# Moving the latents' layer-0 normalisation behind their projections

## What was changed

The eight pieces of a latent chunk are no longer multiplied by the reciprocal root, nor shifted. They are multiplied by their gain alone, four on VectorE and four on ScalarE. With x for a token, g for the gain, b for the shift, W for the weights and s for the deviation (the root of mean square plus epsilon), the old projection is ((x g) / s + b) W. The new one computes (x g) W + s (b W), which is s times the old: b W (`bm`, 1472 columns) is computed once in the prompt stage as high and low bf16 parts, and s (`stdT`) comes in by a ninth matmul. Keys, queries and latents have an RMS norm of their own behind the projection, which takes s out again; its epsilon is scaled by the variance (`varT`) with one more matmul in each sum. The rotary key is multiplied by 1/s, and the values, whose tokens lie on partitions, by a reciprocal gathered with small matmuls. The statistics of chunks 2 to 5 are computed during `latent_kv` of the chunk before. The values get one product more for each 128 tokens (deviation times `bm`) and a 2-column product each, and ScalarE copies them in three parts instead of one. In `latent_q` the compressed query is projected first and its up-products are put between. Banks are handed out by the ring.

```diff
+        def sums_pe(g, n, var=None):
             room(g.h)
+            if var is not None:
+                T.wait_ge(x_var.sem, var + 1)
+                T.matmul(banks[g.h.b][:, 0:n], epsw[:, {64: 0, 256: 1, 384: 2}[round(1 / g.inv)], :], varT[var % 2][:, 0:n],
+                         start=True, stop=False)
...
+        BM = [[(wkv, 0, 512, 0, 0)], [(wkv, 512, 576, 0, 512), (wq, 0, 448, 64, 576)], [(wq, 448, 896, 0, 1024)]]
+        def bm_pe(i):                      # in p_tensor, between keys_b(3) and the values' products
+            room(hbm[i])
+            T.wait_ge(bm_sh.sem, 2)
+            for w, c0, c1, o, to in BM[i]:
+                for kc in range(8):
+                    ins = T.matmul(banks[hbm[i].b][0:2, o:o + c1 - c0], sh2[:, kc, :], w[:, kc, c0:c1], start=(kc == 0), stop=(kc == 7))
+            ins.then_inc(bm_mm.sem, bm_mm.one())
+        def bm_dve(i):                     # in p_vector, between the Kbp and the Vbp copies
...
+            V.tensor_copy(bm[0:2, a:b], four).then_inc(own_dve.sem, own_dve.one())
+            V.tensor_tensor(bm[32:34, a:b], four, bm[0:2, a:b], ALU.subtract).then_inc(bm_done.sem, bm_done.one())
+            V.tensor_copy(bm[64:66, a:b], bm[0:2, a:b]).then_inc(bm_sh.sem, bm_sh.one())
...
+        def stat_act(S, done=None):
...
+            A.activation(lnv[:, 0:n], banks[S.h.b][:, 0:n], AF.Ln, bias=epsb[:, 0:1], scale=1.0 / 1024).then_inc(S.h.empty, 1)
+            A.activation(std[:, 0:n], lnv[:, 0:n], AF.Exp, scale=0.5).then_inc(x_std.sem, x_std.one())
+            A.activation(varT[S.b][:, 0:n], lnv[:, 0:n], AF.Exp, scale=1.0).then_inc(x_var.sem, x_var.one())
+            A.activation(rsx[S.b][64:96, 0:n], lnv[64:96, 0:n], AF.Exp, scale=-0.5).then_inc(x_rs.sem, x_rs.one())
+        def stat_dve(S):
...
+            V.tensor_copy(t[:, 0:n], std[:, 0:n]).then_inc(x_hi.sem, x_hi.one())
+            V.tensor_tensor(t[64:128, 0:n], std[64:128, 0:n], t[64:128, 0:n], ALU.subtract).then_inc(x_lo.sem, x_lo.one())
...
+        def xt_dve(ci, c):
+            V.tensor_scalar(xt_to(ci)[:, c, :], SX[ci].x(c), gm[0][0][:, c, 1:2], None, ALU.mult).then_inc(x_dve.sem, x_dve.one())
+        def xt_act(ci, c):
+            A.activation(xt_to(ci)[:, c, :], SX[ci].x(c), AF.Copy, scale=gm[0][0][:, c, 1:2]).then_inc(x_act.sem, x_act.one())
...
             def lin(h, w, c0, rows):
                 room(h)
                 for kc in range(8):
-                    T.wait_ge(n_out.sem, N.out0 + kc + 1)
-                    ins = T.matmul(banks[h.b][0:rows, 0:n], w[:, kc, c0:c0 + rows], hsrc[:, kc, hoff:hoff + n], ...)
+                    T.wait_ge((x_dve, x_act)[kc % 2].sem, 4 * ci + kc // 2 + 1)
+                    T.matmul(banks[h.b][0:rows, 0:n], w[:, kc, c0:c0 + rows], src[:, kc, :], start=(kc == 0), stop=False)
+                T.wait_ge(x_lo.sem, ci + 1)
+                T.matmul(banks[h.b][0:rows, 0:n], bm[:, o:o + rows], stdT[ci % 2][:, 0:n], start=False, stop=True).then_inc(h.full, 1)
...
             def kv_tensor():               # latent_kv
                 lin(hk, wkv, 0, 128)
                 lin(h0, wkv, 256, 128)
                 lin(h1, wkv, 384, 128)
-                sums_pe(tk.g, n)
+                if stats:
+                    stat_pe(N)             # the next chunk's sum of squares
+                sums_pe(tk.g, n, ci)
                 lin(hpe, wkv, 512, 64)
                 swap_pe(tk, n)
+                sums_pe(gc, n, ci)
...
-                sums_pe(gc, n)
-                if NM is not None:
-                    norm_sums_pe(NM)
             def kv_scalar():
                 square_act(tk.g, 0, n)
                 gain_act(tk, cst("gk"), n)
                 square_act(gc, 0, n)
+                if N is not None:
+                    xt_act(nxt, 1)
                 square_act(gc, 1, n)
-                app.act(acts[0])
-                rstd_act(tk.g, n)
-                app.act(acts[1])
...
+                if N is not None:
+                    xt_act(nxt, 3)
+                rstd_act(tk.g, n, zerob)
+                if stats:
+                    stat_act(N)
+                rstd_act(gc, n, zerob)
+                if N is not None:
+                    xt_act(nxt, 5)
+                    xt_act(nxt, 7)
+                A.wait_ge(x_tok.sem, ci + 1)
+                for i in range(nt):        # values, one copy for each 128 tokens, scaled by the token's reciprocal
+                    ins = A.activation(Va[:, vt[i], :]..., AF.Copy, scale=rtok[S.b][:, 2 * i:2 * i + 1])
             def kv_vector():
-                app.dve(dves[0])
+                if N is not None:
+                    xt_dve(nxt, 0)
+                    xt_dve(nxt, 2)
                 turn_dve(tk, KaT[:, a:kb], tb, n, nk)
-                app.dve(dves[1])
+                if stats:
+                    stat_dve(N)
...
+                if N is not None:
+                    xt_dve(nxt, 4)
+                    xt_dve(nxt, 6)
+                V.reciprocal(rtok[S.b][:, 0:2 * nt], banks[hv.b][:, 384:384 + 2 * nt]).then_inc(x_tok.sem, x_tok.one())
...
             def q_tensor():                # latent_q
-                for m in range(4):
-                    lin(tq[m].h, wq, m * 128, 128)
-                    if m >= 1:
-                        sums_pe(tq[m - 1].g, n)
-                        swap_pe(tq[m - 1], n)
-                lin(hx[0], wq, 512, 128)
-                sums_pe(tq[3].g, n)
-                swap_pe(tq[3], n)
-                lin(hx[1], wq, 640, 128)
-                lin(hx[2], wq, 768, 128)
-                sums_pe(gx, n)
-                norm_sums_pe(NM)
-                T.wait_ge(hx[2].empty, hx[2].done)
-                (up-products of both halves)
+                for i in range(3):
+                    lin(hx[i], wq, 512 + 128 * i, 128)
+                lin(tq[0].h, wq, 0, 128)
+                sums_pe(gx, n, ci)
+                for m in range(1, 4):
+                    lin(tq[m].h, wq, m * 128, 128)
+                    sums_pe(tq[m - 1].g, n, ci)
+                    swap_pe(tq[m - 1], n)
+                T.wait_ge(hx[2].empty, hx[2].done)
+                ups(0)
+                sums_pe(tq[3].g, n, ci)
+                swap_pe(tq[3], n)
+                ups(1)
```

More of the change, by code:

```diff
@@ L395, in build_program @@
         V.memset(blkb[64:128, 64:128], 1.0).then_inc(made.sem, made.one())
+        for e in (T, A):
+            e.wait_ge(made.sem, 5)
         A.wait_ge(ld_const.sem, 16)
@@ L406, in build_program @@
         sqr = [mem.alloc("sqr%d" % i, [512], BF16) for i in range(4)]
-        rs = [mem.alloc("rs%d" % i, [512], F32) for i in range(3)]
+        rs = [mem.alloc("rs0", [512], F32)]
+        bm = mem.alloc("bm", [1472], BF16)
+        epsw = mem.alloc("epsw", [3, 128], BF16)
+        sel = mem.alloc("sel", [2], BF16)
+        sh2 = mem.alloc("sh2", [8, 2], BF16)
+        rtok = [mem.alloc("rtok%d" % i, [6], F32) for i in range(2)]
         tm = [mem.alloc("tm%d" % i, [512], F32) for i in range(3)]
@@ L553, in sums_pe, with rstd_act @@
                 T.wait_ge(r_sq.sem, i + 1)
-                T.matmul(banks[g.h.b][:, 0:n], g.ones[:], sqt[i % 4][:, 0:n], start=(q == 0), stop=(q == len(g.tiles) - 1)
+                T.matmul(banks[g.h.b][:, 0:n], g.ones[:], sqt[i % 4][:, 0:n], start=(q == 0 and var is None),
+                         stop=(q == len(g.tiles) - 1)
                          ).then_inc(r_mm.sem, r_mm.one())
-        def rstd_act(g, n):
+        def rstd_act(g, n, bias=epsb):
             r = rst[g.j % 3]
@@ L588, in build_program @@
         G.dma_start(out=woute[:], in_=d_woute).then_inc(ld_woe.sem, ld_woe.dma())
+        V.memset(bm[:], 0.0).then_inc(made.sem, made.one())
+        V.memset(epsw[:], 0.0).then_inc(made.sem, made.one())
+        V.memset(sel[:], 0.0).then_inc(made.sem, made.one())
+        V.memset(zerob[:], 0.0).then_inc(made.sem, made.one())
+        V.wait_ge(made.sem, 9)
+        for i, count in enumerate((64, 256, 384)):
+            V.memset(epsw[0:1, i, :], count * EPS).then_inc(made.sem, made.one())
+        for r in (0, 64):
+            V.memset(sel[r:r + 1, :], 1.0).then_inc(made.sem, made.one())
         NP = Norm(lambda c: xTp[:, c, :], TP)
@@ L638, in build_program @@
         hkb += [hold(ring(), readers=2) for m in range(2)]
-        for _ in range(6):
+        hbm = [hold(ring(), by=bm_done, at=i + 1, told=False) for i in range(3)]
+        for _ in range(3):
             ring()
@@ L771, in p_vector @@
                 V.tensor_copy(Kbp[0:64, 2 * m + 1, :], banks[hkb[m].b][64:128, :]).then_inc(hkb[m].empty, 1)
+            for i in range(3):
+                bm_dve(i)
             for t in range(4):
@@ L1217, in build_program, with __init__, stat_pe @@
             mod_dve(k, banks[5][:, 4 * (k - 8):4 * (k - 8) + 4])
-        NW = []
+        SX = []
+        class Stat:
+            def __init__(self, i, x, n):
+                self.i, self.x, self.n, self.b = i, x, n, i % 2
+                SX.append(self)
+        def stat_pe(S):
```

(142 more changed lines are left out.)

184 lines of the change are left out of this document (87 added, 97 removed).

## The computation

```python
def rmsnorm(x, g):
    y = x * rsqrt(mean(x * x, axis=-1, keepdims=True) + NORM_EPS)      # 1e-6
    return y * g

h = rmsnorm(x, W['g_mix_norm'][l]) * (1 + sc1) + sh1                   # sc1, sh1 from the conditioning
q_a, k_a, v_a, cq, ckv, kpe = split(h @ w_in, SPLIT_E)                 # 512, 128, 128, 384, 256, 32 columns
q_a = rmsnorm(q_a.reshape(B, T, 8, 64), g_qn)                          # per head
k_a = rmsnorm(k_a.reshape(B, T, 2, 64), g_kn)
q_b = rmsnorm(cq, g_cq) @ w_uq
ckv = rmsnorm(ckv, g_ckv)
# rotary turns of q_a, k_a, the last 32 of each head of q_b, and kpe; then attention
```

## Where the time went without the edit

| | before |
|---|---|
| median of 3 runs, us | 1322.53 (1321.71 to 1436.36) |
| the profiled execution's own time, us | 1320.36 |
| span of its slowest core, us (8 cores: 1313.6 to 1319.3) | 1319.3 |
| TensorE busy | 1159.0 us (88%) |
| VectorE busy | 724.2 us (55%) |
| ScalarE busy | 763.9 us (58%) |
| GpSimd busy | 144.6 us (11%) |

### Profiler output for the unedited kernel

One profiled execution on the slowest core, in us unless ns is written; L12 is line 12 of the kernel. 1 busy time (PEld: TensorE's weight loads), 2 busy tenths in 40 slices (PEclk: granted clock), 3 DMA queues, 4 the chain that ended last, 5 costly groups with the idle time before them and its releaser, 6 DMA issues.

```text
span 1319.3 us, 26335 instructions; the slowest of 8 cores (1313.6 to 1319.3 us)
## 1 busy us (share of the span) xinstructions
PE 1159.0 (88%) x8348; PEld 736.3 (56%) x8348; DVE 724.2 (55%) x1312; ACT 763.9 (58%) x1242; POOL 144.6 (11%) x219
## 2 busy tenths in 40 slices
PE   2677878689999999999999999997678998998997
PEld 1234444346888888545555555465344554647886
DVE  0358466655355433486666611367566888436743
ACT  2466556559999999473434411367576666434431
POOL 2040203220001000000000001000001222101100
PEclk9987998789999999999999999999889999999999
DMA  9992502124543953455333063360203555808811
GB/s 177 178 206 36 121 25 97 56 54 93 97 75 72 161 93 54 69 96 96 63 65 64 11 115 67 63 113 1 44 1 58 94 94 96 146 0 177 148 29 65
DMA packets 33360, 111.32 MB, mean 84 GB/s; under 512 B 5200, under 2 KB 12272, under 8 KB 32080
## 3 DMA queue, kind: packets, MB, share of 16 engines
q0 software_dynamic: 22752, 86.30, 39.8%
q1 hardware_dynamic: 10064, 22.94, 5.8%
q10 hardware_dynamic: 416, 0.40, 0.1%
HBM read 188.43 MB, written 5.85 MB: 147 GB/s over the span
## 4 chain that ended last, share of the span: by engine, by line
PE 73%; DVE 10%; issue 7%; ACT 6%; DMA 3%; POOL 1%; DVEq 0%; ACTq 0%; POOLq 0%
PE ps L1907 18%; PE ps L1984 12%; PE ps L1121 8%; PE ps L1109 8%; PE ps L2308 5%; PE ps L1303 3%; PE ps L1392 3%; DMA w<-w_mod 3%; PE ps L968 2%; PE ps L956 2%; PE ps L652 2%; DVE tm L481 1%; PE ps L447 1%; PE ps L2084 1%; PE ps L2148 1%
## 5 line engine op out<-in xcount | busy, mean ns | idle before, releaser
L1154 ACT ACTIVATE pt<-ps 128x1024 bf16<-128x1024 f32 x240 | 221.8, 1117 | 9.6 <-PE ps L1109 8.9
L1907 PE MATMUL ps<-h2s,wup 128*128 128x385 bf16 (+3 forms) x1408 | 199.0, 302 | 5.6 <-DMA wup<-w_up_r 2.6
L1907 PEld LDWEIGHTS ps<-h2s,wup 128*128 128x128 bf16 x1408 | 137.6, 98 | 66.0 <-issue 7.5
L1920 ACT ACTIVATE ct<-ps,consts 128x384 f32<-128x384 f32 (+2 forms) x110 | 71.2, 649 | 137.9 <-PE ps L1907 101.9
L1004 ACT ACTIVATE pt<-ps 128x518 bf16<-128x518 f32 (+5 forms) x160 | 86.8, 567 | 39.8 <-PE ps L968 37.3
L1945 DVE SCALAR_TENSOR_TENSOR ct<-ps,consts,ct 128x258 f32<-128x258 f32 (+3 forms) x110 | 64.9, 590 | 72.3 <-ACT ct L1920 72.2
L1984 PE MATMUL ps<-actT,wdn 128*128 128x384 bf16 (+1 forms) x528 | 98.9, 344 | 0.0
L2308 PE MATMUL ps<-h2p,wup 128*128 128x512 bf16 x352 | 91.3, 388 | 4.2 <-DVE ct L2330 3.5
L440 ACT ACTIVATE sqr<-xTs 128x384 bf16<-128x384 f32 (+2 forms) x64 | 30.0, 470 | 101.8 <-DVE xTs L1264 101.7
L1264 DVE SCALAR_TENSOR_TENSOR xTs<-ps,mod,xTs 128x384 f32<-128x384 f32 (+2 forms) x64 | 35.0, 551 | 95.4 <-PE ps L1984 74.8
L447 PE MATMUL ps<-sqr,onesb 128*128 128x384 bf16 (+4 forms) x136 | 43.1, 336 | 41.6 <-ACT sqr L440 32.7
(11 more groups left out here) (266 smaller groups left out, 2130.7 us busy)
## 6 DMA issues: line engine op xcount, KB each, us to landing
wup<-w_up_r POOLq DMA_DIRECT2D x66, 512.0 KB, 5.4
wa<-w_mod POOLq DMA_DIRECT2D x36, 512.0 KB, 10.0
wdn<-w_down_r POOLq DMA_DIRECT2D x8, 704.0 KB, 10.2
wdx<-w_down_r POOLq DMA_DIRECT2D x8, 704.0 KB, 14.6
wm<-w_mod POOLq DMA_DIRECT2D x8, 512.0 KB, 15.9
woute<-w_out_e POOLq DMA_DIRECT2D x2, 2048.0 KB, 27.4
xTs<-xc SPq DMA_DIRECT2D x2, 1536.0 KB, 25.7
xab<-xc SPq DMA_DIRECT2D x4, 768.0 KB, 6.7
```

Source lines behind the costliest of these rows:

```text
L1154: A.activation(pt[q % npt][:].rearrange("p i h w -> p i (h w)"), ps[:, h.b:h.b + 2, :], AF.Exp, scale=units[u]["scale"]).then_inc(h.empty, 1)
L1907: ins = T.matmul(banks[h.b][:, 0:c1 - c0], wup[q % 4][:, kc, w0:w0 + 128], U["h"][:, kc, c0:c1], start=(kc == 0), stop=(kc == 7))
L1920: A.activation(ct[i % 4][:, 0:v1 - v0], banks[hg.b][:, s_:s_ + v1 - v0], AF.Identity, bias=cb[:, jj:jj + 1], scale=cw[:, jj, 1:2]).then_in ...
```

## Timing with the edit

Slower: a run takes 0.71% more time than it did.

The kernel became slower: 1332.03 us median (1330.82 to 1332.38, 4 runs) against 1322.22 us (the median of four runs of the kernel before), a ratio of 1.0071 with a 95% interval of 1.0058 to 1.0083. That is outside the forecast range of 1296 to 1319 us and on the other side of the time before, close to the 1333 us named for "slower instead", but, as will be seen, for another reason. The profiled execution took 1332.38 us, its slowest core 1330.1 us.

A forecast was written before the change was run, and what follows sets the result against it. No single engine was taken to bound the kernel from about 147 to 286 us; the path hops between engines. The terms -16 - 8 - 2 + 5 + 5 gave -16 us, so 1307 us, range 1296 to 1319.

The forecast's parts named there:

- slower instead: Whole kernel: ScalarE's queue stays as long, saving shrinks to 8 us, 14 us of products and 5 us of copies paid: 1333 us.
- VectorE gets nine copies and subtractions, at about 0.6 us each, 5 us on the path.: Prompt stage: nine VectorE instructions behind the keys' copies, ahead of the copies that free the banks, add 5 us.
- The products for the shift mostly fit into TensorE's idle time from 73.9 to 79.7 us.: Prompt stage: 1472 columns times 8 cost TensorE 5.0 us, mostly fitting into its idle time.
- A key-only chunk takes 13 to 14 us, bound by ScalarE's queue, against 19: 16 us in all.: Latents' key-only chunks: without the serial path through the root, each of four saves about 4 us, 16 us.
- The query chunks lose the wait for GpSimd's squares, 8 us, and 2 us more: Two query chunks: wait ahead of the up-products goes, about 4 us each, 8 us; reordered `cqn` hides 2 us.
- Added products 9 us, of which 5 us count.: Latents: some 56 products of 384 columns at 0.163 us, 9 us; 5 us fall in query chunks, rest fills idle time.
- Behind the latents nothing changes.: After the latents' projections: no change in time, attention being bound by TensorE.

## Afterwards

### Why the prediction was wrong

Two steps of the prediction failed. One made the kernel slower, the other took away the gain.

What made it slower is one instruction. In the prompt stage VectorE copies the first piece of the shift's products (2 rows of 512 bf16 elements) from one place of SBUF to another, and it took 10.60 us where the second such copy took 0.28 us. GpSimd was running sixteen squares without a gap beside it, and the copy ended 0.16 us after the last of them. TensorE's value products for the prompt and all behind them waited. With that copy read from PSUM instead, the cores' mean span fell from 1325.6 to 1314.9 us, level with the 1314.7 us of the kernel before; with the copy kept and the squares made to wait for it, to 1312.9 us. The first product of the latents came 10.4 and 11.9 us earlier. So the collision costs 10 to 13 us, the whole of the 9.8 us by which the changed kernel is slower.

Without the collision the kernel is level and not 16 us faster. The reason is the chunks with keys and values alone: they were to save 16 us, and together they took 60.1 us against 58.9 before.

Point by point:

- "VectorE gets nine copies and subtractions, at about 0.6 us each, 5 us on the path." This is the step that turned the sign. Eight of the nine took 0.27 to 0.69 us; the ninth took 10.60 us. The price came from copies out of PSUM in the profile before, and no row that the prediction rests on had a copy inside SBUF beside a GpSimd instruction. The page before did show GpSimd at work in this stretch, and its timeline has the sixteen squares there:

```profile
78.05 12.58 POOL L604 TENSOR_TENSOR sqw<-xTs 128x384 bf16<-128x384 f32 x16
```

  The prediction did not weigh them. The prompt stage became 12.5 us longer, not 5; with the copy mended 2.1 us longer, so that the rest of the term was too dear.
- "The products for the shift mostly fit into TensorE's idle time from 73.9 to 79.7 us." Right in the main: on the slowest core they ran from 75.3 to 80.4 us, and the stage without the collision is 2.1 us longer in all. The reading was a little off: TensorE ran two products in that stretch before, at 76.48 us, and was idle for 4.8 us of it.
- "A key-only chunk takes 13 to 14 us, bound by ScalarE's queue, against 19: 16 us in all." This is the second step that failed, and it was wrong in two ways. The 19 us was the distance of one pair of chunks; from one chunk's first product to the next the four took 13.5, 18.5, 14.8 and 12.0 us before (the last has 128 tokens), 58.9 us together. Four chunks of 13 to 14 us are 52 to 56 us, so that by its own size the step could save 3 to 7 us, not 16. And the 13 to 14 us were not reached, since the sum of an engine's work was taken as the period and PSUM was not weighed. TensorE stands idle for 4.4 to 8.2 us ahead of each of the last three chunks: the next chunk's first projection gets the bank that VectorE's write of `ckvn` frees, and the fifth piece of its tokens is written behind `ckvn` as well. Giving it an early bank gained nothing; moving the two pieces ahead cost 3.8 us; both together gained 6.8 us. Then the last chunks came 13.7 and 11.8 us apart by their fifth products, about the 13 to 14 us that was forecast, and the four took 50.6 us. So the work of a chunk was sized well; the time before, and the order on the engines, were what failed.
- "The query chunks lose the wait for GpSimd's squares, 8 us, and 2 us more", with 5 us of added products against it. The net was forecast as 5 us and measured as 8.1: from the first product of chunk 0 to that of chunk 1 the time fell from 39.6 to 33.3 us, and from there to that of chunk 2 from 38.3 to 36.5 us. But from chunk 2 to chunk 3 it rose from 13.5 to 18.9 us. By the trace VectorE ends the second query chunk's work only at about 237 us, with the additions of its rotary part (3.91 us for four, 2.30 us in the chunk's first half) beside the squares of chunk 4, and TensorE then waits 8.2 us for `ckvn`. No kernel without those squares was run, so what they cost is not shown.
- "Added products 9 us, of which 5 us count." Right in kind, and too dear: with all of them left out the kernel took 3.1 us less.
- "Behind the latents nothing changes." From attention on this is so, 1015 to 1016 us. But the stage in between, keys and values from the compressed latents, went from 18.7 to 22.5 us. VectorE carries it with 30 copies, and attention's first product waits for a bank that one of the last copies frees. On every core attention started 3.6 us ahead of the end of these copies before, and 1.2 us ahead after. In the two kernels with other banks in the key-only chunks, which also moves the ring for this stage, it started 0.25 us behind that end, again on every core. So 2.4 of the 3.8 us go with the place at which the ring stands. The rest lies at the stage's start: on one and the same core the first copy began 3.0 us behind the stage's first product, and 2.2 us before, and each of the first copies had to wait for its product, where three of them ran without a wait before. What causes this stays open.
- The side named for "slower", 1333 us, met the time and not the mechanism, which is luck: it had ScalarE's queue and the products paid in full, and both are refuted, by 3.1 us for the products and by ScalarE having 6.9 us less to do.

The Trainium skill, in SBUF — State Buffer, section "Who interferes with whom", says that copies and casts, when their operands meet certain conditions, can enter a mode in which VectorE uses a port pair that it shares with GpSimd, and that "Whoever issues first gets the shared pair for the whole instruction" while the other blocks. That this copy is held and one from PSUM is not, is what the runs here show (10.60 us against 0.68 us); that it is held through this port pair, no run here shows. By the whole instruction the wait would be one square, some 0.8 us by this case's rows, and the copy 1.1 us, an estimate; here it waited out some thirteen of them, and the measurement decides.

### What to carry to other kernels

Before a VectorE copy inside SBUF is put into a chain, look at GpSimd's row of the timeline at that time. Beside a dense run of GpSimd instructions such a copy took here as long as what was left of the run; reading the same values from PSUM (0.68 us) or starting GpSimd's work a few microseconds later removed it.

A saving is taken from the time of the whole stage before, and not from one distance times the number of chunks: the four chunks here took 58.9 us, and four times the one distance of 19 us is 76.

The period of a chunk here was not the largest sum of an engine's work. It was the way from its first product to the write that frees the bank which the next chunk takes first. The wait had two conditions, a bank and an operand, and mending one of them gained nothing or lost 3.8 us; both together gained 6.8 us. Nine banks a chunk, handed out of eight in a ring, made the next chunk start on one that is freed late.

### What the runs showed of the hardware that was not expected

- A bf16 copy of 2 rows by 512 elements inside SBUF takes 0.28 us alone and took 10.60 us beside a gapless run of GpSimd multiplies of 0.79 us each. On the eight cores of the same execution it took 8.53 to 10.74 us, and always ended 0.14 to 0.16 us after the run. GpSimd's run was not slowed (12.57 us with the copy waiting, 12.58 us before).
- It is not so for every instruction of VectorE with operands in SBUF. Beside eight squares later in the same execution (8.12 us in all, 1.02 us each), a multiply of f32 tokens into bf16 and additions of two SBUF operands were slowed and not held. The changed kernel's timelines of VectorE and GpSimd, with four of the additions undisturbed in the first row (two of the multiplies take 0.74 us undisturbed):

```profile
227.35 2.30 DVE L1708 TENSOR_TENSOR QbT<-t,t 32x384 bf16<-32x384 f32 x4 [0.47 <-DVE t L1703]
...
233.27 3.91 DVE L1708 TENSOR_TENSOR QbT<-t,t 32x384 bf16<-32x384 f32 x4
237.21 1.77 DVE L1492 TENSOR_SCALAR hfw<-xab,gm 128x384 bf16<-128x384 f32 x2
```

```profile
233.74 8.12 POOL L1290 TENSOR_TENSOR sqx<-xcc 128x384 bf16<-128x384 f32 x8 [14.63 <-PE ps L1282]
```

The Trainium skill, in SBUF — State Buffer, section "Who interferes with whom", has VectorE instructions with two SBUF inputs contend with GpSimd instructions that read SBUF. The trace agrees: the additions of the rotary part, with two such inputs, took 0.98 us each beside the squares and 0.57 us undisturbed.

- TensorE pays for a gap twice, in the gap and in the products behind it. From 240 to 250 us, with most of the 8.2 us of idle time in it, the granted clock of the changed kernel's slowest core was 0.57, near the lower of the two levels, 1.2 GHz; the kernel before, which waited 1.6 and 2.3 us there, was granted 0.51. After the gap of 4.8 us ahead of a key-only chunk eight products took 2.72 us at a granted clock of 0.50, where they take 1.46 us behind unbroken work. With the gap cut to 1.3 us, by other banks and another order, the next eight took 1.46 us, at a granted clock of 1.00.
